# How many weight loads are in flight, and which buffers they take first, in a decoder layer on eight cores

## What was changed

Loads up to number 87 may have nine in flight, loads 99 to 109 two, all others from 88 on three. The order in which new homes join the ring is changed. `sample_flips` is split: its transposes come right after `scores(1)`, and the two small products that need `srow_ready` become `sample_heads`, at the end of `k` = 1. `sample_values` moves from the end of `k` = 2 to behind `scores(2)`, `sample_turn` from `k` = 3 to 2. VectorE and ScalarE follow: `sample_columns` is split in the same way.

```diff
-NEW_HOMES = {36: "rows", 48: "compressed", 56: "keys", 57: "decay", 62: "weights", 63: "values", 64: "squares", 68: "gates", 82: "selected",
-             83: "selected_too", 84: "pages", 85: "first_pages", 86: "second_pages", 87: "strips", 88: "window_keys",
-             89: "mask", 90: "windows", 91: "rest_of_mask", 92: "values_too", 93: "turned"}
+NEW_HOMES = {36: "rows", 48: "compressed", 59: "decay", 60: "keys", 62: "squares", 63: "values", 64: "weights", 69: "gates",
+             79: "selected", 80: "selected_too", 85: "first_pages", 86: "pages", 87: "second_pages", 88: "window_keys", 89: "strips",
+             90: "mask", 92: "windows", 93: "rest_of_mask", 96: "turned", 97: "values_too"}
...
-        IN_FLIGHT = 3
+        LATE_OUT, EARLY_UP, LATE_UP = 88, 99, 110
+        def in_flight(r):
+            return RING if r < LATE_OUT else 2 if EARLY_UP <= r < LATE_UP else 3
...
-                if g >= slot_of(("up", 0)):
-                    sp.wait_ge(landed[(r - IN_FLIGHT) % RING], 16 * ((r - IN_FLIGHT) // RING + 1))
-                elif r >= RING:
-                    sp.wait_ge(landed[r % RING], 16 * (r // RING))
+                if r >= RING:
+                    first = r - in_flight(r)
+                    sp.wait_ge(landed[first % RING], 16 * (first // RING + 1))
...
             def sample_flips():
...
-                pe.wait_ge(srow_ready, 1)
+                pe.wait_ge(vrow_read, 1)
...
-                mm(ps[:, 7, 472:496], con_("ones", rows=8), sdiag[:, :, :].rearrange("p j r -> p (j r)"), start=True, stop=True)
-
+                mm(ps[:, 7, 472:496], con_("ones", rows=8), sdiag[:, :, :].rearrange("p j r -> p (j r)"), start=True, stop=True).then_inc(spT_done, 1)
+
+            def sample_heads():
+                pe.wait_ge(spT_read, 1)
+                pe.wait_ge(srow_ready, 1)
                 for t in range(2):
                     mm(ps[:, 7, 200 + t:201 + t], hrow[:, 2 * t:2 * t + 2, :].rearrange("p h d -> p (h d)"), con_("ones", 0, 1, 1), start=True, stop=True)
...
             def sample_values():
-                pe.wait_ge(spT_read, 1)
+                pe.wait_ge(spT_read, 2)
...
             for k in range(NP + 2):
                 if k < NP:
                     scores(k)
+                if k == 2:
+                    sample_values()
                 if k in ADA_STEP:
                     products(ADA_STEP[k])
+                if k == 1:
+                    sample_flips()
...
                 if k == 1:
-                    sample_flips()
+                    sample_heads()
                 elif k == 2:
-                    sample_values()
-                elif k == 3:
                     sample_turn()
...
```

More of the change, by code:

```diff
@@ L1204, in _ @@
                         copy(pcT[:, g, :], ps[0:NCP, b, 0:G * NQ]).then_inc(pcT_read, 1)
-                elif k == 3:
+                elif k == 2:
                     act.wait_ge(spv_done, 1)
@@ L1544, in sample_columns, with sample_head_columns @@
                     V.tensor_tensor(ptS[:, lo:hi, :], turned_rows[:, lo:hi, :], sfac[:, j, :].unsqueeze(1).broadcast_to([P, hi - lo, 8]), ALU.mult)
-                V.tensor_tensor(ptS[0:1, 21:23, :], ps[0:1, 7, 168:184].rearrange("p (j r) -> p j r", r=8), sfac[0:1, 0:2, :], ALU.mult)
+                V.tensor_tensor(ptS[0:1, 21:23, :], ps[0:1, 7, 168:184].rearrange("p (j r) -> p j r", r=8), sfac[0:1, 0:2, :], ALU.mult).then_inc(spT_read, 1)
+            def sample_head_columns():
+                dve.wait_ge(spT_done, 2)
                 V.tensor_tensor(mix[:, 4:6, NQ], ps[:, 7, 200:202], mqo[:, 2:4, NQ], ALU.mult).then_inc(smix_ready, 1)
@@ L1549, in sample_state @@
             def sample_state():
-                dve.wait_ge(spT_read, 1)
+                dve.wait_ge(spT_read, 2)
                 for hh in range(4):
@@ L1585, in _ @@
                     prompt_weights()
+                elif k == 1:
+                    sample_columns()
                 if k < NP:
@@ L1591, in _ @@
                 elif k == 1:
-                    sample_columns()
+                    sample_head_columns()
                 elif k == 2:
```

## The computation

```
mod = silu(c) @ ada_w + ada_b                     # 48 loads of 512 KB: "ada"
h = rmsnorm(x) * (1 + sc1) + sh1
p = h @ w_in                                      # 20 loads: "in"
o_nsa = compressed, selected and window attention, mixed by gates
o_m = mlstm(...);  o_p = pool_mix(...)
x = x + gt1 * (concat(o_nsa, o_m, o_p) @ w_out)   # 8 loads: "out"
h2 = rmsnorm(x) * (1 + sc2) + sh2
a, b = split(conv3(h2 @ w_up))                    # 44 loads: "up"
x = x + gt2 * ((silu(a) * b) @ w_down)            # 22 loads: "down"
```

## Baseline

| what | before |
|---|---|
| median of 3 runs | 333.55 us (333.01 to 335.77) |
| profiled execution, its own time | 331.83 us |
| span of its slowest core (core 2) | 330.0 us |
| spans of the eight cores | 317.7 to 330.0 us |
| PE busy | 261.1 us, 79% |
| DVE busy | 142.2 us, 43% |
| DMA | 85.47 MB, mean 259 GB/s |
| chain that ended last | PE 53%, DMA 31%, issue 9% |
| TensorE's stretches on core 2 | attention to 212 us, output rows mixed in to 228 us, up 235 to 292 us, down to 324 us |

### One profiled run, no edit

The page is one execution under the profiler, slowest core; times in us unless marked ns, Lnnn a source line. Parts: engine busy times, 40 slices in busy tenths (PEclk is TensorE's granted clock), DMA queues, the critical chain, the costliest instruction groups (busy, mean ns, idle before and its releaser), DMA issues.

```text
span 330.0 us, 10804 instructions; the slowest of 8 cores (317.7 to 330.0 us)
## 1 busy us (share of the span) xinstructions
PE 261.1 (79%) x4775; PEld 228.7 (69%) x4775; DVE 142.2 (43%) x520; ACT 66.8 (20%) x177; POOL 44.1 (13%) x66
## 2 busy tenths in 40 slices
PE   0064989899992889999999999995788787749585
PEld 0033768788891678987978878785788777749475
DVE  1062112269210050824522576744378977771111
ACT  2053121330000120111024252531211011021111
POOL 3000203333323410000400050400000000001000
PEclk9999999999998768999999997999599999999986
DMA  7999799979799091996979969988888899869881
GB/s 152 329 338 345 262 256 284 267 244 273 238 281 333 23 321 39 252 298 229 322 225 319 331 164 259 267 276 305 277 270 291 298 303 296 270 238 274 297 271 43
DMA packets 24239, 85.47 MB, mean 259 GB/s; under 512 B 3204, under 2 KB 3652, under 8 KB 24192
## 3 DMA queue, kind: packets, MB, share of 16 engines
q1 hardware_dynamic: 21744, 78.06, 75.4%
q0 software_dynamic: 2448, 6.72, 6.5%
HBM read 83.52 MB, written 1.25 MB: 257 GB/s over the span
## 4 chain that ended last, share of the span: by engine, by line
PE 53%; DMA 31%; issue 9%; DVE 2%; SPq 2%; ACT 1%; DVEq 0%; ACTq 0%; POOLq 0%
DMA pbuf<-in_cache,pidx 20%; PE ps L999 14%; DMA raw<-in_weights 10%; PE ps L643 9%; PE ps L1017 5%; PE ps L540 4%; PE ps L590 3%; PE ps L871 3%; PE ps L947 2%; PE ps L857 2%; DMA vm<-in_weights 2%; SPq L411 1%; PE ps L730 1%; PE ps L880 1%; PE ps L785 1%
## 5 line engine op out<-in xcount | busy, mean ns | idle before, releaser
L590 PE MATMUL ps<-hbuf,raw 128*128 128x257 f32 (+1 forms) x128 | 31.4, 406 | 0.0
L590 PEld LDWEIGHTS ps<-hbuf,raw 128*128 128x128 f32 x128 | 25.7, 204 | 4.4
L453 POOL DMA_INDIRECT pbuf<-in_cache,pidx x16 | 16.4, 1023 | 66.2 <-DMA pbuf<-in_cache,pidx 43.4
L546 PE MATMUL ps<-raw,sc 128*32 128x128 f32 x256 | 10.8, 325 | 14.4 <-DMA raw<-in_weights 14.4
L1044 ACT ACTIVATE hbuf<-ps 128x352 f32<-128x352 f32 (+1 forms) x23 | 9.4, 428 | 53.3 <-PE ps L999 51.9
L546 PEld LDWEIGHTS ps<-raw,sc 128*32 128x32 f32 x256 | 8.1, 129 | 17.0 <-issue 14.2
L1044 ACT ACTIVATE modw<-ps 128x128 f32<-128x128 f32 (+2 forms) x18 | 6.3, 351 | 66.6 <-PE ps L652 29.8
L999 PE MATMUL ps<-lbuf,raw 128*64 128x68 f32 x352 | 13.1, 232 | 4.3 <-issue 4.3
L540 PE MATMUL ps<-raw,sc 128*32 128x128 f32 x384 | 16.0, 274 | 0.0
L999 PEld LDWEIGHTS ps<-lbuf,raw 128*64 128x64 f32 x352 | 12.2, 145 | 4.7 <-issue 4.7
L643 PEld LDWEIGHTS ps<-raw,hbuf 128*128 128x128 f32 x128 | 14.4, 192 | 1.1 <-issue 1.1
(11 more groups left out here) (458 smaller groups left out, 592.6 us busy)
## 6 DMA issues: line engine op xcount, KB each, us to landing
raw<-in_weights SPq DMA_DIRECT2D x82, 512.0 KB, 8.2
mbuf<-in_weights SPq DMA_DIRECT2D x10, 512.0 KB, 5.8
fm<-in_weights SPq DMA_DIRECT2D x10, 512.0 KB, 5.5
pbuf<-in_weights SPq DMA_DIRECT2D x6, 512.0 KB, 5.9
kN<-in_weights SPq DMA_DIRECT2D x5, 512.0 KB, 14.6
dt<-in_weights SPq DMA_DIRECT2D x5, 512.0 KB, 6.0
xbuf<-in_xT SPq DMA_DIRECT2D x4, 513.0 KB, 10.0
wbuf<-in_weights SPq DMA_DIRECT2D x4, 512.0 KB, 4.6
```

Of the source, the lines that this page charges most:

```text
L453: V.indirect_dma_start(pg[:, j, :], None, cache, bass.IndirectOffsetOnAxis(ap=pidx[:, j:j + 1], axis=0))\
L546: last = mm(ps[strips[k % 4], 6 + c % 2, i * P:(i + 1) * P], sc[:, k, :], chunk(item, i * KD + k), start=(k < 4), stop=(k >= 4))
L590: last = mm(ps[:, b, 0:cols.stop - cols.start], chunk(item, k), h[:, k, cols], start=(k == 0), stop=(k == KD - 1))
```

## Expected

The prediction took the landing of the last queued weight load to bound the kernel. Its terms, 4 - 2.7 + 1, were summed to a gain of about 2.5 us, giving 331.0 us, range 327.0 to 335.0.

## Measured

The changed kernel took 332.88 us, median of 20 executions, beside 332.74 us for the kernel before, also 20. The forecast gain didn't come: the medians are equal, and by the ratio the kernel is slower by 1.4%. (The fastest of the 20 executions are 328.78 us before and 330.00 us after, 0.4% apart.) The profiled executions are alike too: 331.94 us after and 331.83 us before.

What follows compares the result with a forecast made beforehand.

Steps and rivals of the forecast that it cites:

- The end hangs on the loads: At the kernel's end, the last stretch before the final sums is two landings, 5.27 and 5.12 us, TensorE idle for much.
- The 4 us for nine in flight: Weight queue during the attention: up to nine loads in flight bring back most of 5.4 us, counted as 4 us.
- Homes come free well ahead of the queue: Weight queue under nine in flight: buffers freed early enough to leave room for the deeper queue; no size of its own.
- The 2.7 us for two in flight: Loads 99 to 109: two in flight thins the weight stream, 0.25 us for each of 11, 2.7 us lost.
- The price of nine in flight to TensorE: In the attention, nine in flight starves TensorE of instructions; no size of its own given.
- the sentence on the other side: Nine in flight starves TensorE in the attention, two drops the stream to 2.4 us a load: 337.5 us; slower by over 1%: 0.13.
- The 1 us for fewer stalls: TensorE's nine unexplained stalls in up, 11.8 us in all, shorten under two in flight; 2 us, counted as 1 us.
- an "if" in the prediction: TensorE's stalls in up, 11.8 us: if they are instructions coming late behind weight traffic, two in flight shortens them.

## Looking back

### Why the prediction was wrong

Forecast was a gain of 2.5 us: 4 won by nine loads in flight in the attention, 2.7 lost by two in flight in up, 1 won by fewer stalls of TensorE; the three add up to 2.3. (Up and down are the kernel's last two products.) Measured was no gain, and by the ratio of 1.0137 a loss of 1.4%.

**The main cause: two loads in flight thinned the weight stream by as much as nine in flight had advanced it.** Over the eight cores of the profiled executions, load 98 left 5.1 us earlier than before (230.2 for 235.3 us). The next 12 loads, up to 110, then took 27.3 us in place of 22.3, and load 110 was level (257.5, 257.6). From there on both kernels have three in flight, and the last loads left at the same time (311.8, 311.7). In three later traces, all of one chip, the lead was smaller and the loss no less (28.2 us for those 12 loads, 22.8 with three in flight): load 98 left 2.1 us earlier with the whole change, and 0.2 us earlier with three in flight in place of two, than in a kernel with the old depth up to there. That the thinning costs time, and isn't slack, shows where two in flight for those 11 loads were the only change to the kernel before: TensorE waited 7.8 us a core for weights between the issue of load 110 and that of the last one (before: none), and the kernel took 355.5 us where the one before took 350.3 (undisturbed: 341.0 where it took 334.2 and 338.6). With two in flight for 41 loads, on top of the whole change, it was 3.7% slower than the kernel before. That the forecast gain comes when the two are taken back was not shown.

**The second cause, at the same place: nine in flight delays TensorE.** The attention up to the end of the output rows took 46.8 us a core in place of 45.0, in later traces 47.7 to 48.9. With the new order of homes and sample rows but three in flight it took 45.2, so the depth does it and not the order. Idle stretches of over 1.5 us in the turning of the prompt's probability rows: none on the 24 cores of the three traces with three in flight there, 12 on the 40 cores of the five with nine, up to 3.6 us long. Each ended 0.9 to 1.6 us after an instruction packet landed, and in ten of the twelve TensorE's clock went to 0.50 for 3.4 to 6.8 us, from within the stretch or up to 0.4 us behind it.

Point by point:

- "The end hangs on the loads" was half right. The chain showed landings at the end of the slowest core, but TensorE sat idle for only 0.5 and 0.4 us on weights in that core's down, not for much of them as forecast; it was right behind the stream. Before, down ended 1.2 to 1.4 us after the last landing on three cores of the five that have it on record, but 5.3 and 6.8 us after it on the other two: there the end hung on TensorE already. When three in flight were put back for the 11 loads, the stream's end came 5 us earlier than in the whole change on the same chip, and TensorE ended last instead, 7.3 and 5.8 us after the last landing in two traces; the kernel took 347.8 us beside 350.3 before on one chip and 355.7 beside 352.5 on another, so no gain that shows there either.
- The 4 us for nine in flight: near in size in the first trace alone. From load 72 to load 98 the stream took 60.4 us in place of 64.0, and a start 1.5 us earlier, ahead of the deeper queue, came on top; in the four later traces with nine in flight it took 62.5 to 63.8. Where the nine were the only difference between two kernels they brought 2.4 and 2.9 us (63.3 and 62.8 for 65.7).
- "Homes come free well ahead of the queue", the reason given for those 4 us, failed. It held with three in flight (no wait for a home over 1.2 us from load 72 on); with nine the queue waited for homes on all eight cores, 3.1 to 4.3 us before load 79, until the sample's rows were turned, and 3.6 to 7.3 us before load 85, until its values were done. What homes that come free sooner would bring was not run.
- The 2.7 us for two in flight: the step that failed. The estimate was 0.25 us a load, from no row; measured were 5.0 us over 12 loads, 0.42 each. In the other traces with two in flight the same 12 took 28.2 to 29.2 us, with three 22.3 to 22.8. With this term the sum for the stream is about nothing, as measured.
- The price of nine in flight to TensorE failed too: it stood only in the sentence on the other side, with no term in the sum. It was 1.8 us in the profiled execution, 2.5 to 3.7 us where the nine were the only difference. That sentence had both mechanisms, and its 2.4 us a load with two in flight is near the 2.3 measured (27.3/12); its time of 337.5 us was not reached (332.88).
- The 1 us for fewer stalls: the mechanism was right, its worth nil. Idle time in up and down behind instructions, from the issue of load 99 to that of the last, fell from 17.5 to 13.1 us a core, but while the stream ended no earlier that was waiting moved to another place.

That instructions are what TensorE waits for there was an "if" in the prediction; the traces bear it out. The kernel before has 129 idle stretches of over 0.3 us after 170 us, on all cores, that the profile lays to nothing, and they end 1.26 to 1.57 us (5th to 95th percentile) after a packet of 16,384 bytes on the instruction queue. The Trainium skill, on the page "Runtime: NRT & Kernel Launch", section "Instruction fetch mechanics", says that each sequencer streams its instructions in 16 KiB blocks through a DMA queue of its own, at a cost that is mostly hidden. The trace agrees on the blocks; the cost wasn't hidden here, with those 17.5 us of idle time a core in up and down of the kernel before.

Not settled: what makes the 1.4%. The trace accounts for a gain that is gone, and for 1.8 us that TensorE lost in the attention; over its eight cores down ended 1.7 us earlier than before (318.3 for 320.0), but the attention had begun 1.6 us earlier too (179.6 for 181.2), and on the slowest core down ended level (323.8, 323.9). A granted clock of 0.81 held two cores from 246 us on in the changed kernel's trace and from 312 us before, but over the kernels of this study it went with no one part of the change: with three in flight one trace has none of it and the other has four cores with it from 254 to 260 us. The slowest core is one of the two with it from 246 us. The clock alone doesn't hold that core level: its last load left at 316.97 us, and on the four cores where that landing is on record down ended 5.6 to 8.0 us after the issue, which makes 322.6 to 325.0 us by estimate, where 323.8 was measured. Whether the denser work of TensorE calls the 0.81 up was not shown.

### What to carry to other kernels

Where weights and instructions come through the same DMA engines, as here (the page before lists both queues as shares of the same 16, 75.4% and 0.8%), the depth of the weight queue is one setting with two prices: too shallow thinned the stream, too deep delayed TensorE. Price both sides per load from the trace before moving it, and look at which of the two ends last and how closely the other follows. Here TensorE's down ended 1.2 to 6.8 us after the last landing, and moving the depth made now the one and now the other end last. A deeper queue also needs its buffers sooner, so look for waits on homes, not on landings alone. A lead in the stream is worth something only if no later stretch has a thinner stream, so compare the issue time of the last load, not of the first.

### What the runs showed of the hardware

- With two loads of 512 KB in flight for some 23 of 30 us the DMA engines moved 218 to 243 GB/s a core, with three throughout 267 to 292 GB/s, in the same stretch and over all eight cores: 2.3 us a load (27.3/12) in place of 1.9 (22.3/12).
- In the idle stretches that the profile lays to nothing TensorE went on about 1.4 us after an instruction packet ended (median of 129 stretches before: 1.42), and a gap of 3.1 us in the attention went with a granted clock of 0.50, 1.2 of 2.4 GHz, that held in the 4 us after it.
- There is a third granted level, 0.81, which came to both cores of a pair at once: cores 2 and 3 at 246.0 and 245.8 us in the changed kernel, with cores 0 and 1 never at it in that trace. The Trainium skill, "TensorE: Matmul & The Clock Gate", section "Seeing it yourself", has a peak-current limiter at 13/16 of the clock that takes a whole die of four cores; the level agrees, but in six of these eight traces one pair of a die went to it, for a time at least, without the other.
